# A hybrid diffusion layer on eight cores: recurrence gates one job up, shared table loads, the first turns one step up

## The chip, the cores and the metric

The kernel runs on all 8 cores of one Trainium2 chip. Each core has a TensorE (matmuls), a VectorE, a ScalarE, a GpSimd and a SyncE that issues most DMAs; each engine works through its own instruction list in order and waits on semaphores. The metric is device microseconds of the slowest core. Every core computes 128 of the 1024 latent tokens (a block of 8 rows by 16 columns of the grid) and, for what runs along the whole sequence, the whole sequence.

## The reference

One layer. The 1024 latent tokens (and 256 context tokens) are normalised and modulated, multiplied by one input projection, and the result is split over three mixers:

```python
p = h @ w_in                    # latents
pc = hc @ w_in                  # context
y_hy = hyena_mixer(p[..., :s1], ...)          # short convolution, then two FFT convolutions with gates
y_na = na_latent(q, k, v, k_ctx, v_ctx, rpb)  # windowed attention plus all context keys
y_lru = lru_mixer(p[..., s2:], pc[..., s2:])  # bidirectional gated linear recurrence
y = concat([y_hy, y_na, y_lru]) @ w_out
x = x + gt_m * rmsnorm(y)
x = x + gt_f * rmsnorm(swiglu(modulated(x)))
```

The recurrence, which the change is about, is computed for each of two directions:

```python
r = sigmoid(u @ wa + ba);  i = sigmoid(u @ wi + bi)
log_a = -LRU_C * r * softplus(-lam)
a = exp(log_a)
b = sqrt(-expm1(2 * log_a)) * (i * u)
h = scan(h = a * h + b)         # forwards, and backwards
```

## The kernel before

TensorE runs a list of **jobs**, numbered from 0 (`JOBS`, made by `schedule`). A job multiplies one feature tile (128 columns of `w_in`, as a high and a low part, w_hi and w_lo, three products) with tokens, and writes one of two PSUM banks (`j % 2`); a later job may use the bank once the earlier result was evacuated (semaphore `lfree`). Jobs 0 to 5 make the recurrence's input r (all 1280 tokens), jobs 6 to 13 the Hyena features h0 and h1 (two tiles each, every tile in two halves of 512 tokens). From job 14 on come the tiles for the core's own window: v0, g0, v1, g1, v2 and so on, where a split tile has a window job and a context job, and between them **adaLN jobs** (L2132) that multiply 1 MB of `ada_w` each. Between these jobs the tables `BETWEEN` and `AFTER` place the Hyena work: `turn` (transposes of a convolved channel tile, L2082), `fwd` (half of the first stage of the forward transform, L2098), `inner` and `inv`.

The recurrence has four **blocks** q = 0 to 3, called blocks 1 to 4 here (channel half q // 2, direction q % 2). For each, TensorE makes the gates (L2071, after the jobs in `GATES_AFTER`); ScalarE turns them with Tanh into l_r and l_i (`lru_gates`, L924), then runs Exp and Tanh (L931, L933) and a Sqrt (L936), for which another function table must be loaded, as it must be again for the next Tanh; VectorE combines them (`lru_input`, L1503 to L1505), scans (`lru_forward`, `lru_backward`) and, for blocks 2 and 4, adds both directions and picks the core's tokens (`lru_join`, L1522 to L1529). Blocks 1 and 3 share one set of buffers and blocks 2 and 4 the other, so ScalarE's gates of block 4 wait until VectorE has finished block 2's join:

```python
if q >= 2:
    act.wait_ge(l_done, q - 1)
```

`l_done` is counted up by the forward scan of block 1, the join of block 2, the forward scan of block 3 and the join of block 4. After block 4's join VectorE makes the four short convolutions (`short_conv`, L1554 to L1556); the first allows turn 0 on TensorE. Before that `own_input` (L1475) makes the core's own columns for the jobs of g, h2 and q.

Until job 13 the even jobs are evacuated by VectorE (`lat_out`, L1468) and the odd ones by ScalarE (L910); from `ACT_ONLY` on ScalarE evacuates all. ScalarE also makes w_hi (`lat_split`, L903) and GpSimd w_lo (`lat_rest`, L1166) for the next tile. SyncE loads the raw tiles; its load of tile v1 (`lat_raw`) waits until GpSimd's w_lo of tile v0 is made, and stands in its list ahead of the first loads of the adaLN weights (L688).

Of the kernel before, what the change touches and what calls it, by code (L numbers as in the profile page):

```python
# [22 lines left out]
ACT = mybir.ActivationFunctionType  # L23
# [86 lines left out]
BETWEEN = {("v", 1): [("turn", 0)], ("k", 0): [("turn", 2), ("turn", 3)], ("k", 2): [("inner",), ("fwd", 1, 0), ("fwd", 1, 1)]}  # L110
AFTER = {("v", 1): [("turn", 1)], ("g", 1): [("fwd", 0, 0), ("fwd", 0, 1)], ("q", 0): [("inv", 0), ("inv", 1)]}
# [13 lines left out]
GATES_AFTER = {7: 0, 8: 1, 10: 2, 11: 3}  # L125
ACT_ONLY = SEQ_JOBS
# [106 lines left out]
def program(nc, A, out):  # L233
    ctx = ExitStack()
    with ctx:
# [521 lines left out]
        def _(act):  # L757
# [169 lines left out]
            def lru_decay(q, acts):  # L927

                c, d, b = q // 2, q % 2, q % 2
                act.wait_ge(l_gate, q * 6 + 6)  # L930
                act.activation(l_a[b][:], l_r[b][:], ACT.Exp, scale=lam[:, 7, d * 2 + c:d * 2 + c + 1],  # L931
                               bias=lam[:, 7, d * 2 + c:d * 2 + c + 1])
                act.activation(l_r[b][:], l_r[b][:], ACT.Tanh, scale=lam[:, 2, d * 2 + c:d * 2 + c + 1],  # L933
                               bias=lam[:, 2, d * 2 + c:d * 2 + c + 1]).then_inc(l_act, 1)
                act.wait_ge(l_act, acts + 1)
                act.activation(l_r[b][:], l_r[b][:], ACT.Sqrt, scale=0.25).then_inc(l_act, 1)  # L936
# [49 lines left out]
            for what, *args in ORDER:  # L986
# [21 lines left out]
                if j == 9:  # L1008
                    lru_gates(1)
                if j == 11:  # L1010
                    lru_gates(2)
# [9 lines left out]
                if j == 7:  # L1021
                    lru_decay(0, 0)
                if j == 9:
                    lru_decay(1, 2)
                if j == 11:
                    lru_decay(2, 4)
                if j == 12:
                    lru_gates(3)
                    lru_decay(3, 6)
# [223 lines left out]
        def _(dve):  # L1253
# [253 lines left out]
            def lru_forward(q):  # L1507

                link(dve.tensor_tensor_scan(l_h[:], l_a[0][:], l_i[0][:], 0.0, ALU.mult, ALU.add))
                dve.nop().then_inc(l_done, 1)  # L1510
# [217 lines left out]
            def gate_own():  # L1728
# [8 lines left out]
                     8: lambda: (lru_input(0, 2), lru_forward(0)), 10: lambda: (lru_input(1, 4), lru_backward(1), lru_join(1)),  # L1737
                     12: lambda: (lru_input(2, 6), lru_forward(2))}
# [6 lines left out]
            lru_input(3, 8)  # L1745
# [611 lines left out]
```

## Time and profile before

| what | value |
|---|---|
| median of 3 runs | 538.47 us (530.96 to 571.31) |
| profiled execution | 537.6 us; span of its slowest core, core 4, 535.8 us |
| spans of the 8 cores | 519.2 to 535.8 us |
| TensorE busy on core 4 | 474.6 us (89%) |
| VectorE busy | 403.6 us (75%) |
| ScalarE busy | 268.8 us (50%) |
| GpSimd busy | 161.3 us (30%) |
| TensorE's share of the chain that ended last | 48% |
| VectorE's share of it | 26% |

The span runs from the first to the last instruction of a core. The profiled execution's time is 1.8 us longer than the slowest span. The busy shares are means over stages with different limits, so a change in one stage is read from that stage: its timeline (each instruction with its start, its duration and the idle time ahead of it) and the chain of work that ended last. Here the stage is that from the gates of block 2 to the end of the first Hyena transform, about 180 to 262 us on core 4.

### The profile page before, as it was taken

Reading aid. Unit: us, or ns where it says so; the run is one execution under the profiler, and the core shown is the slowest. Engines: PE = TensorE matmul, PEld = TensorE weight load, DVE = VectorE, ACT = ScalarE, POOL = GpSimd, SP = SyncE. Lnnn points to the kernel's source line nnn. Section 1 sums busy time; section 2 is a strip of 40 time slices with the busy share of each in tenths; the row PEclk is TensorE's granted clock in tenths of the full one; section 3 lists DMA queues with packets and bytes.
Section 4 is the critical chain, followed back from the end, with each engine's and each line's share of the span. In section 5 each row is a group of like instructions: output and inputs, shape, how many; then the busy total and the mean of one; then the engine's idle time right before and its main releaser. Section 6 shows DMA issues by size and latency. Waiting matters only on the chain.

```text
span 535.8 us, 6746 instructions; the slowest of 8 cores (519.2 to 535.8 us)
## 1 busy us (share of the span) xinstructions
PE 474.6 (89%) x2536; PEld 368.3 (69%) x2536; DVE 403.6 (75%) x547; ACT 268.8 (50%) x397; POOL 161.3 (30%) x91
## 2 busy tenths in 40 slices
PE   3399799999899999889999899868979499998994
PEld 0233568888796666777887687668867378877773
DVE  3789755786349666898799945991664869999996
ACT  1576287673333976613223013111568576875872
POOL 0274414765056221020100010000565225434541
PEclk9999699999899999989888788876878879999999
DMA  7599965744402101479988994520979999999941
GB/s 188 175 290 328 320 201 157 216 138 143 114 17 63 35 6 40 110 214 292 285 243 255 279 286 131 191 78 2 288 223 304 326 311 324 313 304 334 344 162 39
DMA packets 77483, 108.08 MB, mean 202 GB/s; under 512 B 4987, under 2 KB 51689, under 8 KB 77323
## 3 DMA queue, kind: packets, MB, share of 16 engines
q1 hardware_dynamic: 76323, 103.80, 62.8%
q10 hardware_dynamic: 1128, 3.85, 2.4%
q8 instruction: 20, 0.33, 0.3%
q14 instruction: 12, 0.10, 0.1%
HBM read 102.58 MB, written 4.73 MB: 200 GB/s over the span
## 4 chain that ended last, share of the span: by engine, by line
PE 48%; DVE 26%; DMA 7%; issue 4%; ACT 2%; SPq 2%; POOL 0%; DVEq 0%; ACTq 0%
DVE wb_lo L506 12%; PE ps L2055 11%; PE ps L2233 6%; PE ps L2058 6%; PE ps L2071 3%; DMA lrows<-larow 3%; PE ps L1936 3%; PE ps L2098 3%; PE ps L1923 2%; PE ps L1943 2%; DMA tb<-in_rpb_win 2%; PE ps L2132 2%; PE ps L2040 2%; PE ps L2110 2%; DMA xin_w<-in_x_win 2%
## 5 line engine op out<-in xcount | busy, mean ns | idle before, releaser
L506 DVE TENSOR_TENSOR wb_lo<-wb,wb_hi 128x1024 fp32r<-128x1024 f32 (+1 forms) x57 | 88.9, 1616 | 4.8 <-ACT wb_hi L1049 4.6
L506 POOL TENSOR_TENSOR wb_lo<-wb,wb_hi 128x1024 fp32r<-128x1024 f32 (+1 forms) x23 | 57.9, 2520 | 73.1 <-ACT wb_hi L1049 73.1
L1049 ACT ACTIVATE wb_hi<-wb 128x1024 fp32r<-128x1024 f32 (+1 forms) x80 | 73.0, 986 | 9.2 <-PE ps L2233 7.5
L1166 POOL TENSOR_TENSOR w_lo<-raw,w_hi 128x1024 fp32r<-128x1024 f32 x10 | 26.1, 2612 | 136.1 <-ACT w_hi L903 136.1
L2055 PE MATMUL ps<-ha_hi,w_hi 128*128 128x512 f32 (+3 forms) x176 | 63.2, 369 | 2.2 <-DVE p_xr L1468 1.9
L2055 PE MATMUL ps<-ha_lo,w_hi 128*128 128x512 f32 (+3 forms) x176 | 61.5, 359 | 0.0
L2055 PEld LDWEIGHTS ps<-ha_hi,w_hi 128*128 128x128 f32 x176 | 36.6, 208 | 12.3 <-issue 6.5
L2055 PEld LDWEIGHTS ps<-ha_lo,w_hi 128*128 128x128 f32 x176 | 36.7, 208 | 2.9
L2233 PE MATMUL ps<-wb_hi,h2T_hi 128*128 128x512 f32 (+1 forms) x96 | 36.8, 390 | 0.0
L2233 PE MATMUL ps<-wb_hi,h2T_lo 128*128 128x512 f32 (+1 forms) x96 | 36.4, 386 | 0.0
L2058 PE MATMUL ps<-ha_hi,w_lo 128*128 128x512 f32 (+3 forms) x176 | 35.7, 347 | 0.0
L2058 PEld LDWEIGHTS ps<-ha_hi,w_lo 128*128 128x128 f32 x176 | 29.8, 197 | 3.0
L1173 POOL TENSOR_TENSOR w_lo<-raw,w_hi 128x1024 fp32r<-128x1024 f32 x8 | 19.5, 2442 | 38.8 <-ACT w_hi L805 38.8
L1568 DVE TENSOR_TENSOR fx<-fx 128x512 f32<-128x512 f32 x50 | 30.4, 684 | 0.3
L983 ACT ACTIVATE larow<-ps 128x256 f32<-128x256 f32 x16 | 6.2, 385 | 47.0 <-DMA lrows<-larow 34.5
L2132 PE MATMUL ps<-lada,silp 128*32 128x256 f32 x256 | 20.3, 442 | 7.8 <-DMA lada<-in_ada_w 4.0
L2233 PE MATMUL ps<-wb_lo,h2T_hi 128*128 128x512 f32 (+1 forms) x96 | 22.8, 376 | 1.5 <-DVE wb_lo L506 1.5
L2055 PE MATMUL ps<-hw_hi,w_hi 128*128 128x384 f32 x64 | 23.9, 373 | 0.0
L2055 PE MATMUL ps<-hw_lo,w_hi 128*128 128x384 f32 x64 | 23.0, 360 | 0.0
L2058 PE MATMUL ps<-hw_hi,w_lo 128*128 128x384 f32 x64 | 14.9, 383 | 7.9 <-DVE w_lo L1686 7.9
L910 ACT ACTIVATE vT<-ps 128x384 f32<-128x384 f32 (+1 forms) x8 | 3.5, 438 | 35.6 <-PE ps L2058 35.6
L2233 PEld LDWEIGHTS ps<-wb_hi,h2T_hi 128*128 128x128 f32 x96 | 18.9, 197 | 3.6 <-issue 0.3
(295 smaller groups left out, 1118.1 us busy)
## 6 DMA issues: line engine op xcount, KB each, us to landing
wb<-in_ffn_w_gu SPq DMA_DIRECT2D x10, 2048.0 KB, 15.0
lada<-in_ada_w SPq DMA_DIRECT2D x32, 512.0 KB, 6.6
raw<-in_w_in SPq DMA_DIRECT2D x22, 512.0 KB, 6.6
wb<-in_ffn_w_down SPq DMA_DIRECT2D x5, 2048.0 KB, 11.7
ada<-in_ada_w SPq DMA_DIRECT2D x4, 2048.0 KB, 21.5
raw<-in_ktab SPq DMA_DIRECT2D x8, 512.0 KB, 6.9
spec<-kev SPq DMA_DIRECT2D x32, 128.0 KB, 2.3
kf<-spec SPq DMA_DIRECT2D x16, 256.0 KB, 6.0
```

Of the source, the lines that this page charges most:

```text
L506: engine.tensor_tensor(piece(i, p, wb_lo), piece(i, p, wb), piece(i, p, wb_hi).bitcast(F32), ALU.subtract).then_inc(signal, 1)
L1049: act.activation(piece(i, p, wb_hi), piece(i, p, wb), ACT.Copy).then_inc(wp_hi, 1)
L1166: pool.tensor_tensor(w_lo[:, b, :], raw[:, fi % 2, :], w_hi[:, b, :].bitcast(F32), ALU.subtract).then_inc(llo, 1)
L1173: pool.tensor_tensor(w_lo[:, n % 2, :], raw[:, n % 2, :], w_hi[:, n % 2, :].bitcast(F32), ALU.subtract).then_inc(klo, 1)
L1568: link.mark(dve.tensor_tensor(rows(out), rows(a), rows(b), op))
L1936: ins = pe.matmul(bank(k), w_hi[:, x, k * P:(k + 1) * P], eo_lo[:, k, r, :], start=False, stop=last and k in (TILE[4], TILE[7]))
L2055: pe.matmul(dst, w_hi[:, b, k * P:(k + 1) * P], x[:, k, a:z], start=k == 0 and n == 0, stop=False)
L2058: ins = pe.matmul(dst, w_lo[:, b, k * P:(k + 1) * P], hi[:, k, a:z], start=False, stop=k == KT - 1)
L2071: ins = pe.matmul(ps[ee, 2 + g * 3 + part, 0:w_], l_w[ee, g * 4 + d * 2 + c, :], l_u[c][ee, o0:o0 + w_], start=True, stop=True)
L2098: ins = pe.matmul(ps[:, 2 + (2 * i) % 6 + e, r * HY:(r + 1) * HY], tabs[part][:, 2 * (i % 2) + e, r, :], p_hy[:, 2 * o:2 * o + 2, b * P:(b ...
L2132: ins = pe.matmul(ps[32 * (k % 4):32 * (k % 4) + 32, j % 2, 0:MOD_W], silp[:, k, :], lada[n % 2][k // 4][:, k % 4, :], start=k < 4, stop=k ...
L2233: ins = pe.matmul(ps[:, banks[b], 0:width], left(k)[x], chunk(i, ring)[:, k, b * width:(b + 1) * width], start=first and k == lo == x == 0 ...
```

## The change

Five edits of one program:

- the gates of blocks 3 and 4 are made on TensorE after jobs 9 and 10, not 10 and 11;
- ScalarE takes the gates of blocks 3 and 4 at jobs 10 and 11, not 11 and 12, and the Sqrt becomes a step of its own (`lru_root`): those of blocks 3 and 4 both run after the Exp and Tanh of block 4;
- `ACT_ONLY` becomes 10, so that ScalarE evacuates jobs 10 and 12 too;
- VectorE runs blocks 1 to 4 without evacuations between them, and `own_input` after the input of block 4;
- turn 0 comes after g0's job instead of inside v1, turn 1 inside v1, the first half of the forward transform after v1, and only the second half after g1.

```diff
-BETWEEN = {("v", 1): [("turn", 0)], ("k", 0): [("turn", 2), ("turn", 3)], ...}
-AFTER = {("v", 1): [("turn", 1)], ("g", 1): [("fwd", 0, 0), ("fwd", 0, 1)], ...}
+BETWEEN = {("v", 1): [("turn", 1)], ("k", 0): [("turn", 2), ("turn", 3)], ...}
+AFTER = {("g", 0): [("turn", 0)], ("v", 1): [("fwd", 0, 0)], ("g", 1): [("fwd", 0, 1)], ...}
-GATES_AFTER = {7: 0, 8: 1, 10: 2, 11: 3}
-ACT_ONLY = SEQ_JOBS
+GATES_AFTER = {7: 0, 8: 1, 9: 2, 10: 3}
+ACT_ONLY = FIRST[FEATS.index(("h1", 0))]
...
-            def lru_decay(q, acts):
+            def lru_decay(q):
...
-                act.wait_ge(l_act, acts + 1)
-                act.activation(l_r[b][:], l_r[b][:], ACT.Sqrt, scale=0.25).then_inc(l_act, 1)
+            def lru_root(q, acts):
+                act.wait_ge(l_act, acts)
+                act.activation(l_r[q % 2][:], l_r[q % 2][:], ACT.Sqrt, scale=0.25).then_inc(l_act, 1)
...
+                if j == 10:
+                    lru_gates(2)
                 if j == 11:
-                    lru_gates(2)
+                    lru_gates(3)
...
+                if j == 10:
+                    lru_decay(2)
                 if j == 11:
-                    lru_decay(2, 4)
-                if j == 12:
-                    lru_gates(3)
-                    lru_decay(3, 6)
+                    lru_decay(3)
+                    lru_root(2, 6)
+                    lru_root(3, 7)
...
-                     8: lambda: (lru_input(0, 2), lru_forward(0)), 10: lambda: (lru_input(1, 4), lru_backward(1), lru_join(1)),
-                     12: lambda: (lru_input(2, 6), lru_forward(2))}
+                     8: lambda: (lru_input(0, 2), lru_forward(0), lru_input(1, 4), lru_backward(1), lru_join(1),
+                                 lru_input(2, 7), lru_forward(2), lru_input(3, 8))}
...
             own_input()
-            lru_input(3, 8)
             lru_backward(3)
```

ScalarE's list from block 3's Sqrt to block 4's Sqrt, before (l_r_129 belongs to blocks 1 and 3, l_r_130 and l_i_132 to blocks 2 and 4):

```order
L936 ACT_TABLE_LOAD
L936 ACTIVATE l_r_129<-l_r_129 128x1280
L903 ACTIVATE w_hi<-raw 128x1024
L924 ACT_TABLE_LOAD
L924 ACTIVATE l_r_130<-ps,hbias 128x256
L924 ACTIVATE l_r_130<-ps,hbias 128x512 x2
L924 ACTIVATE l_i_132<-ps,hbias 128x256
L924 ACTIVATE l_i_132<-ps,hbias 128x512 x2
L931 ACTIVATE l_a_128<-l_r_130,lam 128x1280
L933 ACTIVATE l_r_130<-l_r_130,lam 128x1280
L936 ACT_TABLE_LOAD
L936 ACTIVATE l_r_130<-l_r_130 128x1280
```

The same place in the change, with the semaphores that each instruction waits for (l_gp: gates made on TensorE, l_done: VectorE's scans and joins, ljob: a job is done):

```order
L924 ACTIVATE l_r_130<-ps,hbias 128x256 [waits l_gp,l_done]
L924 ACTIVATE l_r_130<-ps,hbias 128x512 [waits l_gp] x2
L924 ACTIVATE l_i_132<-ps,hbias 128x256 [waits l_gp]
L924 ACTIVATE l_i_132<-ps,hbias 128x512 [waits l_gp] x2
L910 ACTIVATE p_hy<-ps 128x512 [waits ljob]
L931 ACTIVATE l_a_128<-l_r_130,lam 128x1280 [waits l_gate]
L933 ACTIVATE l_r_130<-l_r_130,lam 128x1280
L939 ACT_TABLE_LOAD
L939 ACTIVATE l_r_129<-l_r_129 128x1280 [waits l_act]
L939 ACTIVATE l_r_130<-l_r_130 128x1280 [waits l_act]
L903 ACTIVATE w_hi<-raw 128x1024 [waits ljob,lraw_ld0]
L910 ACTIVATE p_hy<-ps 128x512 [waits ljob] x2
```

Block 3's Sqrt now stands behind block 4's gates, an evacuation, Exp and Tanh, two table loads are gone, and the w_hi of tile v0 (L903) stands behind both Sqrts.

TensorE's list from the end of g0's job (L2040) to the first transform (L2098), before (the rows of jobs' first two products are left out; L2082 are the turns, L2132 adaLN jobs):

```order
L2040 MATMUL ps<-xown_72,raw 128x128 x5
...
L2058 MATMUL ps<-hw_hi,w_lo 128x384 x8
L2082 MATMUL ps<-ident,conv 128x128 x8
L2132 MATMUL ps<-lada_149,silp 32x256 x4
L2132 MATMUL ps<-lada_150,silp 32x256 x4
...
L2058 MATMUL ps<-ha_hi,w_lo 128x256 x8
L2082 MATMUL ps<-ident,conv 128x128 x8
L2132 MATMUL ps<-lada_151,silp 32x256 x4
L2132 MATMUL ps<-lada_152,silp 32x256 x4
L2040 MATMUL ps<-xown_71,raw 128x128 x3
L2040 MATMUL ps<-xown_72,raw 128x128 x5
L2098 MATMUL ps<-p_hy,tabs_143 128x256 x8
L2098 MATMUL ps<-p_hy,tabs_144 128x256 x8
```

The same place in the change:

```order
L2047 MATMUL ps<-xown_72,raw 128x128 x5
L2089 MATMUL ps<-ident,conv 128x128 x8
...
L2089 MATMUL ps<-ident,conv 128x128 x8
L2139 MATMUL ps<-lada_149,silp 32x256 x4
L2139 MATMUL ps<-lada_150,silp 32x256 x4
...
L2105 MATMUL ps<-p_hy,tabs_143 128x256 x8
L2139 MATMUL ps<-lada_151,silp 32x256 x4
L2139 MATMUL ps<-lada_152,silp 32x256 x4
L2047 MATMUL ps<-xown_71,raw 128x128 x3
L2047 MATMUL ps<-xown_72,raw 128x128 x5
L2105 MATMUL ps<-p_hy,tabs_144 128x256 x8
```

The first turn now stands ahead of v1's window job, the second behind that job, and the first eight matmuls of the transform ahead of an adaLN job and g1's job.

## Rows read from the trace of the kernel before

**Rows 1.** core 4, the chain that ended last, 186 to 262: start, us, what.

```profile
215.87 0.69 DVE p_hy L1468
...
243.21 1.13 PE ps L2082 x8
```

**Rows 2.** core 4, VectorE timeline: start, us, instruction; brackets: idle ahead and releaser.

```profile
196.27 1.48 DVE L1503 SCALAR_TENSOR_TENSOR l_i<-l_i,l_u 128x1280 f32<-128x1280 f32 x1
197.78 3.52 DVE L1504 SCALAR_TENSOR_TENSOR l_i<-l_a,l_i 128x1280 f32<-128x1280 f32 x1
...
207.56 2.67 DVE L1529 SCALAR_TENSOR_TENSOR hown<-l_a,pick,hown 128x128 f32<-128x128 f32 x7
215.87 0.69 DVE L1468 TENSOR_SCALAR p_hy<-ps 128x512 f32<-128x512 f32 x1 [5.64 <-PE ps L2058]
216.48 1.48 DVE L1503 SCALAR_TENSOR_TENSOR l_i<-l_i,l_u 128x1280 f32<-128x1280 f32 x1
...
238.38 3.30 DVE L1555 SCALAR_TENSOR_TENSOR conv<-p_hy,colB,conv 128x1023 f32<-128x1023 f32 x1
```

**Rows 3.** core 4, ScalarE's timeline.

```profile
194.82 1.27 ACT L936 ACTIVATE l_r<-l_r 128x1280 f32<-128x1280 f32 x1
...
199.86 1.64 ACT L924 ACTIVATE l_i<-ps,hbias 128x256 f32<-128x256 f32 x3
...
206.26 1.45 ACT L931 ACTIVATE l_a<-l_r,lam 128x1280 f32<-128x1280 f32 x1
...
209.07 1.28 ACT L936 ACT_TABLE_LOAD   x1
210.36 1.28 ACT L936 ACTIVATE l_r<-l_r 128x1280 f32<-128x1280 f32 x1
211.54 1.04 ACT L903 ACTIVATE w_hi<-raw 128x1024 fp32r<-128x1024 f32 x1
...
213.89 1.63 ACT L924 ACTIVATE l_r<-ps,hbias 128x256 f32<-128x256 f32 x3
215.41 1.64 ACT L924 ACTIVATE l_i<-ps,hbias 128x256 f32<-128x256 f32 x3
```

**Rows 4.** core 4, GpSimd's timeline.

```profile
197.11 2.84 POOL L1166 TENSOR_TENSOR w_lo<-raw,w_hi 128x1024 fp32r<-128x1024 f32 x1 [12.48 <-ACT w_hi L903]
212.66 2.39 POOL L1166 TENSOR_TENSOR w_lo<-raw,w_hi 128x1024 fp32r<-128x1024 f32 x1 [12.70 <-ACT w_hi L903]
237.69 2.91 POOL L1166 TENSOR_TENSOR w_lo<-raw,w_hi 128x1024 fp32r<-128x1024 f32 x1 [22.64 <-ACT w_hi L903]
```

**Rows 5.** core 4, SyncE's timeline: the loads of the adaLN weights.

```profile
221.31 17.68 SPq L688 DMA_DIRECT2D lada<-in_ada_w  x8
```

**Rows 6.** core 4, TensorE's timeline.

```profile
229.51 1.93 PE L2132 MATMUL ps<-lada,silp 128*32 128x256 f32 x16 [4.05 <-DMA lada<-in_ada_w]
...
235.15 1.07 PE L2132 MATMUL ps<-lada,silp 128*32 128x256 f32 x16
...
237.96 0.42 PE L2055 MATMUL ps<-hw_hi,w_hi 128*128 128x384 f32 x1
...
243.21 1.13 PE L2082 MATMUL ps<-ident,conv 128*128 128x128 f32 x8 [0.81 <-DVEq L1557]
...
252.12 5.35 PE L2098 MATMUL ps<-p_hy,tabs 128*128 128x256 f32 x24
257.81 2.39 PE L2098 MATMUL ps<-p_hy,tabs 128*128 128x256 f32 x8 [0.34 <-DVEq L1581]
259.80 0.60 PE L2055 MATMUL ps<-hw_hi,w_hi 128*128 128x384 f32 x1
```

**Rows 7.** core 1, TensorE's first turn in the timeline.

```profile
236.66 1.95 PE L2082 MATMUL ps<-ident,conv 128*128 128x128 f32 x8 [4.87 <-DVEq L1557]
```

**Rows 8.** core 4, one stretch: us; busy PE, PEld, DVE, ACT, POOL; clock; DMA share; GB/s.

```profile
260.00:308.00 48.00, 45.30 (x337) 37.74 (x336) 45.77 (x81) 10.08 (x20) 0.00 (x0) 0.79 0.90 264
```

**Rows 9.** core 3, the same stretch.

```profile
260.00:308.00 48.00, 39.75 (x324) 32.95 (x323) 44.93 (x80) 9.39 (x19) 0.00 (x0) 0.91 0.90 262
```

More of the change, by code:

```diff
@@ L106, in schedule @@
     return out
-BETWEEN = {("v", 1): [("turn", 0)], ("k", 0): [("turn", 2), ("turn", 3)], ("k", 2): [("inner",), ("fwd", 1, 0), ("fwd", 1, 1)]}
-AFTER = {("v", 1): [("turn", 1)], ("g", 1): [("fwd", 0, 0), ("fwd", 0, 1)], ("q", 0): [("inv", 0), ("inv", 1)]}
+BETWEEN = {("v", 1): [("turn", 1)], ("k", 0): [("turn", 2), ("turn", 3)], ("k", 2): [("inner",), ("fwd", 1, 0), ("fwd", 1, 1)]}
+AFTER = {("g", 0): [("turn", 0)], ("v", 1): [("fwd", 0, 0)], ("g", 1): [("fwd", 0, 1)], ("q", 0): [("inv", 0), ("inv", 1)]}
 MODS_AFTER = {("v", 0): 1, ("v", 1): 1, ("v", 2): 1, ("h2", 0): 1, ("k", 0): 1, ("h2", 1): 1, ("k", 1): 1, ("q", 0): 1,
@@ L1021, in _ @@
                 if j == 7:
-                    lru_decay(0, 0)
+                    lru_decay(0)
+                    lru_root(0, 1)
                 if j == 9:
-                    lru_decay(1, 2)
+                    lru_decay(1)
+                    lru_root(1, 3)
+                if j == 10:
+                    lru_decay(2)
                 if j == 11:
-                    lru_decay(2, 4)
-                if j == 12:
-                    lru_gates(3)
-                    lru_decay(3, 6)
+                    lru_decay(3)
+                    lru_root(2, 6)
+                    lru_root(3, 7)
             act.wait_ge(ljob, len(JOBS))
```

## The prediction

> **What bounds the kernel now.** I read the chain of waits first, in the stretch that the change touches. From 190 to 216 us it follows TensorE through the jobs; at 215.87 it goes over to VectorE, which evacuates job 12 [rows 1], and stays on VectorE through blocks 3 and 4 of the recurrence and the first short convolution until turn 0 starts on TensorE at 243.21 [rows 1, 6]. So what starts VectorE's block 3 sets the time of turn 0, and VectorE's timeline says what that is now: the join of block 2 ends at 207.56 + 2.67 = 210.23, VectorE is idle for 5.64 until job 12 is done, evacuates it (0.69), and starts block 3 at 216.48 [rows 2]. The Sqrt of block 3, which block 3 also needs, had ended at 210.36 + 1.28 = 211.64 [rows 3]. The change removes the wait for job 12. The question is when the Sqrt of block 3 now ends.
>
> **Evacuations of jobs 10 and 12.** VectorE loses two of 0.69. The one of job 10 was worth nothing: block 2's first operation started at 196.27, and the Sqrt it needs ended at 194.82 + 1.27 = 196.09; the gain of 0.2 is lost at once, since the next operation is held by GpSimd until about 200 anyway (below). On ScalarE the two copies lie where it waits or behind both Sqrts; job 14 starts about 1 us later, which the wait for the adaLN weights behind it covers (4.05 now [rows 6]).
>
> **Block 3's Sqrt, the main term.** It now follows block 4's gates, and these wait for `l_done`, the join of block 2, because blocks 2 and 4 share buffers. That join still ends at 210.2. From there on ScalarE does: six gate activations, 213.89 to 215.41 + 1.64 = 217.05, so 3.16; an evacuation, about 0.6 (VectorE's takes 0.69); Exp and Tanh, 206.26 to 209.07, 2.81; the table load, 209.07 to 210.36, 1.29; the Sqrt, 1.28 [rows 3]. 210.2 + 3.2 + 0.6 + 2.8 + 1.3 + 1.3 = 219.4, and VectorE starts block 3 at 219.5 where it started at 216.48: **+3.0**. The two saved loads (2 x 1.29) lie in ScalarE time that nobody waits for. What queues behind the waiting gates on ScalarE is the evacuation of job 11 (needed by job 13 at about 216, in time), both Sqrts and the w_hi of tile v0.
>
> One rule bears on the loads. The row shows the Sqrt starting 1.29 after its load starts [rows 3]. The Trainium skill, "ScalarE: Activation LUTs", section "What ACT_TABLE_LOAD costs", puts a switch to another set at about 2.66 us, load and drain together. By it the Sqrt on this path would come 1.4 later and the sum below would be 10.2, not 8.8; the row has no such drain, and I go by the row.
>
> **GpSimd beside VectorE.** w_hi of tile v0 was made at 211.54 and GpSimd's w_lo ran at 212.66, while VectorE was idle [rows 3, 4]. Now w_hi stands behind both Sqrts: 219.4 + 1.3 + 1.0 = 221.7, so GpSimd starts as VectorE's second operation of block 3 runs. This is the pattern of 197.11: there an operation of 1280 columns that followed one under way took 3.52 and not 1.48 [rows 2, 4], 2.0 more. I take **+2.0** (ends: 0, if the operation next to it is not held, and 2.9, GpSimd's longest duration there [rows 4]). The w_lo of tile v1 hits the short convolution now, 3.30 for an operation of 1023 columns, also some 2.0 [rows 2, 4]. SyncE loads the raw tile v1, and behind it the adaLN weights, only when v0's w_lo is made: now at about 221.7 + 2.4 to 2.9 = 224.6, and with the raw tile's own issue the weights start at about 225.2, not 221.31 [rows 5]. TensorE's adaLN jobs and GpSimd's v1 move by the same 4, to about 241.7 to 244.5; VectorE, 5.0 late, then starts the convolution's second operation at 243.4 and is held 1.1, not 2.0: **-0.9** (ends -2.0 and +0.9). So turn 0 can start at 243.21 + 3.0 + 2.0 - 0.9 = 247.3, 4.1 later. `own_input` is only moved within VectorE's list; g0's job, at about 240, has it in time.
>
> **The turns one step up.** TensorE ends g0's job at 237.96 [rows 6], now about 4 later for the weights, at 242. There it now stands before turn 0 until 247.3: some 5 us of idle time, where it waited 0.81. v1's window job, 237.96 to 243.21 - 0.81 = 242.40, was done ahead of the turn and now comes behind it: **+4.4**. The first half of the transform no longer stands directly ahead of the second: its 32 matmuls took 259.80 - 252.12 = 7.68, and at the pace of the first 24 (5.35) they need 7.13, so **-0.5** of waits go [rows 6]. The long wait has one more price. After a wait of 4.05 the 16 matmuls of an adaLN job took 1.93 instead of 1.07 [rows 6], and on core 1 a turn behind a wait of 4.87 took 1.95 against 1.13 on core 4 [rows 6, 7]: about half the pace, as at the lower of the clock's two levels, 1.2 instead of 2.4 GHz, right behind idle time. On core 4 turn 0 now pays this too: **+0.8** (ends 0 and 2, if the job behind it starts slow as well).
>
> **Behind the transform.** From 260 to 308 TensorE is busy for 45.30 of 48 us and VectorE for 45.77 [rows 8]. Both are late by nearly the same, since VectorE's first stage waits for the second half of the transform, which now comes behind an adaLN job and g1's job. Nothing between them waits for a clock of its own; I carry the delay to the end in full.
>
> **Sum.** 3.0 + 2.0 - 0.9 + 4.4 - 0.5 + 0.8 = 8.8 us. Against the profiled execution, 537.6, this is 546.4; the median of the runs shown, 538.47, is 0.9 above that execution, and their fastest, 530.96, is 6.6 below it. I predict **546**.
>
> **The rivals.**
> - *The delay is partly given back.* TensorE has 2.70 us of idle time in 260 to 308 on core 4 [rows 8], and on core 3 8.25 [rows 9]; much of it is waiting for small transfers behind large ones. If these waits shrink because the queues had time to drain, or GpSimd misses VectorE, at most 2.7 or 2.0 goes: 541 to 544. For it: core 3. Against it: on core 4 both engines are nearly full.
> - *The transfers pile up.* The first filter spectra are asked for behind the adaLN job ahead of g1. Until v2's adaLN job there used to be g1's job and the whole transform; now only half the transform is left, 7.13 / 2 = 3.6 us less, while the DMA engines are already busy for 0.90 of the stretch [rows 8]. If their queue is never empty, those 3.6 us become a wait of the adaLN rows: 550. It decides against me if the queue is still full when the spectra are asked for; TensorE's long wait before turn 0 speaks for an emptied one.
> - *ScalarE does not wait for the join, and the change does what its order says.* Then block 3's Sqrt ends at 199.86 + 1.64 = 201.5 plus 0.6 + 2.8 + 3.2 + 0.6 + 2.8 + 1.3 + 1.3 = 214.1 [rows 3], and VectorE starts 2.3 earlier than now. Turn 0 would come at about 241 or, without GpSimd's second hit, 239; with the 4.4 less 0.5 behind it the whole is 536 to 540, not slower. For this the join of block 2 would have to end before 205, and it ends at 210.2 [rows 2] behind a Sqrt that the change does not move.
> - *The chain is off.* The delay of VectorE is as summed, but the 4.4 of v1's job disappear in VectorE's own time, since it has three more convolutions to make after turn 0 is allowed. Then about 4.4: 542, inside the first rival's range. Against it: VectorE's next work after the convolutions needs both halves of the transform, which stand behind that job.
>
> **How the numbers follow.** The sum as it stands, 544 to 548: 0.50. Partly given back, with the last rival, 540 to 544: 0.24. Transfers pile up, 548 to 552: 0.19. No wait for the join, 536 to 540: 0.05. Something else, 0.02. A measurement of this kernel tells about 2% from no change, 10.8 us, so slower by over 2% begins at 548.4: the pile-up and the upper edge of the sum, 0.22. Faster by over 2% would be under 526.8; no case reaches it, 0.02. The rest, 0.76, is within 2%. The range reaches from 534 (the lower cases, 540, less the 6 us by which the fastest run shown lies below the profiled one) to 554 (the pile-up with all of the clock's upper end).
>
> **What the profile after would show.** Right: ScalarE's gates of block 4 start within 0.3 us of the end of block 2's join, some 5 us after ScalarE had nothing to do; one table load between block 3's gates and block 4's Sqrt; VectorE's block 3 starts about 9 us after that join; SyncE's adaLN loads start 3 to 4 us after job 13; TensorE is idle 4 to 6 us ahead of turn 0 and runs it slowly. Wrong: block 3 starts within 5 us of the join (then the rival without the wait); the v2 job starts less than 5 us later than now against job 13 (then v1's job was free); or TensorE's idle time in the 48 us behind the transform changes by more than 2 us, up or down (then the transfers decide).

## The result and the profile after

The changed kernel took 546.23 us (median of 4 runs, 544.68 to 548.68), the kernel before, run beside it, 535.68; the ratio of the undisturbed runs is **1.0265, 95% interval 1.0215 to 1.0315**. It is slower, by about 14 us. (In some runs the cores of one die ran at a lower clock throughout; ratios leave these out, and where this text says how many undisturbed runs a kernel had, it means the others.) The shown trace is of a run of 547.42 us, whose slowest core is core 7 with a span of 545.6.

On ScalarE, core 7 (start, duration, instruction; in brackets the idle time ahead and what ended it), block 4's gates wait, and what follows them is block 3's Sqrt:

```profile
206.44 1.63 ACT L924 ACTIVATE l_r<-ps,hbias 128x256 f32<-128x256 f32 x3 [5.57 <-DVEq L1538]
...
212.79 1.28 ACT L939 ACT_TABLE_LOAD   x1
214.08 2.58 ACT L939 ACTIVATE l_r<-l_r 128x1280 f32<-128x1280 f32 x2
```

The gates start 0.09 us behind the end of block 2's join (203.68 + 2.67 = 206.35, next rows). One table load serves both Sqrts, and the first starts 1.29 behind the start of the load, as in [rows 3].

VectorE, core 7: the join, then block 3's three operations, later the picks of block 4's join; and GpSimd beside it:

```profile
203.68 2.67 DVE L1537 SCALAR_TENSOR_TENSOR hown<-l_a,pick,hown 128x128 f32<-128x128 f32 x7
215.39 1.49 DVE L1511 SCALAR_TENSOR_TENSOR l_i<-l_i,l_u 128x1280 f32<-128x1280 f32 x1 [9.04 <-ACT l_r L939]
216.91 1.49 DVE L1512 SCALAR_TENSOR_TENSOR l_i<-l_a,l_i 128x1280 f32<-128x1280 f32 x1
218.44 3.58 DVE L1513 TENSOR_TENSOR l_i<-l_i,l_r 128x1280 f32<-128x1280 f32 x1
...
235.63 4.64 DVE L1537 SCALAR_TENSOR_TENSOR hown<-l_a,pick,hown 128x128 f32<-128x128 f32 x7
```

```profile
217.69 2.98 POOL L1174 TENSOR_TENSOR w_lo<-raw,w_hi 128x1024 fp32r<-128x1024 f32 x1 [21.61 <-ACT w_hi L903]
236.97 2.38 POOL L1174 TENSOR_TENSOR w_lo<-raw,w_hi 128x1024 fp32r<-128x1024 f32 x1 [16.30 <-ACT w_hi L903]
```

Block 3 starts 9.04 us behind the join; that idle time was 5.64, and ended at job 12's evacuation, in [rows 2]. Two operations are stretched where GpSimd runs: the third of block 3 (3.58, alone 1.49) and the seven picks (4.64, in the join ahead 2.67).

TensorE, core 7: the first adaLN job, turn 0 behind its long wait, the end of v1's window job behind it, then the seventh adaLN job (n = 6, behind the window job of the first h2 tile), and a later one:

```profile
228.33 1.93 PE L2139 MATMUL ps<-lada,silp 128*32 128x256 f32 x16 [5.74 <-DMA lada<-in_ada_w]
...
244.07 1.94 PE L2089 MATMUL ps<-ident,conv 128*128 128x128 f32 x8 [6.60 <-DVEq L1565]
...
250.50 1.56 PE L2065 MATMUL ps<-hw_hi,w_lo 128*128 128x384 f32 x8
...
284.56 1.93 PE L2139 MATMUL ps<-lada,silp 128*32 128x256 f32 x16 [6.29 <-DMA lada<-in_ada_w]
...
313.61 1.07 PE L2139 MATMUL ps<-lada,silp 128*32 128x256 f32 x16 [2.48 <-DMA lada<-in_ada_w]
```

Turn 0 waits 6.60 where it waited 0.81 on core 4 [rows 6], and runs at half pace, 1.94 for 1.13. The job behind it ends at 250.50 + 1.56 = 252.06, 6.0 us after the turn; it took 4.4 before. The granted clock says why, in the page's windows of the same core (length; busy time and instructions of TensorE, its weight loads, VectorE, ScalarE, GpSimd; clock; DMA share; GB/s):

```profile
268.00:316.00 48.00, 38.07 (x321) 31.30 (x320) 42.89 (x77) 9.35 (x19) 0.00 (x0) 0.92 0.89 260
238.00:252.00 14.00, 7.92 (x33) 7.96 (x34) 12.35 (x12) 1.02 (x1) 1.34 (x1) 0.63 0.69 215
```

From 238 to 252, the wait and what follows it, the mean is 0.63, between the two levels of 1.2 and 2.4 GHz; while turn 0 runs, from 244 to 246, it is 0.50, the lower level. The other row is the stretch behind the transform, to be read against [rows 8]: TensorE is busy for 38.07 of 48 us and not for 45.30, at a higher clock and with the DMA engines as full. Its idle time is 9.9 us where it was 2.7. Not all of that is the change: at a clock of 0.79 TensorE needed longer for the same work (16 adaLN matmuls took up to 1.26 us in that stretch, and 1.07 ahead of it [rows 6]), and core 3 of the kernel before, at 0.91, already had 8.25 us idle [rows 9]. Over the 48 us behind each core's own transform the idle time, at the median of the cores in the table below, was 5.2 us in both traces of before and is 7.6 and 8.8 in the two of after. The two largest waits in the row of core 7 are the last two TensorE rows, 6.29 and 2.48, both for adaLN weights. The chain that ended last shows where such a wait comes from (start, length, what):

```profile
272.12 2.47 SPq L688
...
274.63 9.80 DMA lada<-in_ada_w
...
284.56 1.93 PE ps L2139 x16
...
302.34 11.13 DMA lada<-in_ada_w
```

and SyncE's list shows what lay ahead of those weights:

```profile
261.51 0.92 SPq L688 DMA_DIRECT2D lada<-in_ada_w  x2
...
263.98 6.69 SPq L675 DMA_DIRECT2D kf<-spec  x8
...
272.12 4.72 SPq L688 DMA_DIRECT2D lada<-in_ada_w  x2
```

The eight spectra loads (2 MB) start at 263.98. The next pair of adaLN weights, asked for right behind them, takes 4.72 to issue (0.92 for the pair ahead of the spectra) and its last packet comes 12.3 us after the first request. In the kernel before, core 4, the same requests on SyncE and the same seventh adaLN job on TensorE were:

```profile
252.72 8.17 SPq L675 DMA_DIRECT2D kf<-spec  x8
...
266.18 0.93 SPq L688 DMA_DIRECT2D lada<-in_ada_w  x2
```

```profile
273.87 1.26 PE L2132 MATMUL ps<-lada,silp 128*32 128x256 f32 x16 [0.56 <-ACT larow L983]
```

From the spectra's first request to that of the weights it was 13.46 us there, and is 8.14 now; on core 1, at nearly the same clock in both traces, it was 12.31 and is 8.25.

The weights are not the only thing that queues there. After each adaLN job ScalarE copies a row of sums (`larow`, L986) and SyncE sends it off (L698); ScalarE may not write the next row until the last one has left. On cores 0, 1, 3 and 6 the seventh adaLN job's wait, 5.0 to 6.9 us, ended with that copy, and not with the weights. ScalarE and TensorE on core 0:

```profile
289.74 0.38 ACT L986 ACTIVATE larow<-ps 128x256 f32<-128x256 f32 x1 [9.16 <-DMA lrows<-larow]
```

```profile
290.18 1.93 PE L2139 MATMUL ps<-lada,silp 128*32 128x256 f32 x16 [6.86 <-ACT larow L986]
```

**A table to place the loss.** Every kernel of this study has the same landmarks, so their distances from the first operation of VectorE's block 2 can be compared core by core. (Its start hardly moves with the change: 194.6 us at the median of the eight cores before, 194.4 after.) The numbers are medians in us, over the cores whose mean granted clock in that execution was 0.93 or more (4 to 8 of 8): VectorE's block 3; turn 0; end of the first transform; first inverse transform; end of the core. The last column is the stretch from the transform's end to the first inverse, with its smallest and largest core.

| kernel | block 3 | turn 0 | transform ends | inverse | end | transform to inverse |
|---|---|---|---|---|---|---|
| before, shown | 20.2 | 47.0 | 65.0 | 108.1 | 330.4 | 43.5 (43.0 to 50.5) |
| before, again | 20.2 | 47.0 | 64.7 | 109.7 | 332.1 | 45.8 (43.0 to 48.2) |
| after, shown | 23.1 | 51.8 | 74.2 | 121.5 | 342.7 | 48.9 (46.7 to 51.1) |
| after, again | 23.1 | 51.7 | 74.0 | 123.0 | 344.6 | 50.3 (43.1 to 51.2) |
| gates alone | 23.1 | 52.0 | 69.9 | 113.1 | 335.9 | 43.8 (43.0 to 45.3) |
| order alone | 20.2 | 46.9 | 68.9 | 119.4 | 339.1 | 49.9 (44.1 to 52.5) |
| order, spectra at v1 | 20.2 | 46.9 | 68.4 | 111.5 | 335.4 | 43.0 (43.0 to 46.9) |
| after, spectra at v1 | 23.1 | 51.8 | 74.3 | 117.3 | 339.6 | 43.0 (43.0 to 43.0) |
| after, w_hi between | 24.0 | 50.8 | 72.9 | 123.9 | 347.5 | 51.1 (44.4 to 52.8) |
| after, Sqrt first | 14.2 | 44.4 | 64.5 | 111.7 | 333.0 | 47.7 (45.6 to 52.0) |
| Sqrt first, spectra at v1 | 14.2 | 45.6 | 66.0 | 112.6 | 333.6 | 46.1 (44.8 to 47.6) |
| Sqrt first, spectra at v1, old order | 14.2 | 48.8 | 75.2 | 118.4 | 339.4 | 43.2 (43.0 to 43.6) |
| Sqrt first, spectra behind n = 4 | 14.2 | 44.9 | 65.6 | 113.0 | 333.8 | 46.9 (45.4 to 49.5) |

Before and after, in the shown traces: +4.8 to turn 0, +4.4 from there to the transform's end, +4.2 from there to the inverse, -1.1 behind it; 12.3 in all. (Each column is a median of its own, so that differences of columns and the last column differ by up to 1.6.)

### The profile page after: what moved, and what is told of

It reads as the page before. It is cut to its first block, busy times and chain, and to the rows that moved or that the text cites. A ratio compares the mean times of both kernels' runs of the same rounds, so it can differ in the third digit from the quotient of the medians.

```text
span 545.6 us, 6744 instructions; the slowest of 8 cores (529.8 to 545.6 us)
## 1 busy us (share of the span) xinstructions
PE 474.1 (87%) x2536; PEld 371.3 (68%) x2536; DVE 390.1 (71%) x545; ACT 267.1 (49%) x397; POOL 165.2 (30%) x91
## 4 chain that ended last, share of the span: by engine, by line
PE 53%; DVE 20%; DMA 8%; ACT 3%; issue 2%; SPq 2%; DVEq 0%; POOL 0%; ACTq 0%
PE ps L2240 15%; PE ps L2062 9%; DVE wb_lo L506 5%; PE ps L2065 5%; DMA lada<-in_ada_w 4%; PE ps L2105 3%; PE ps L1943 3%; PE ps L1930 2%; PE ps L1950 2%; DMA tb<-in_rpb_win 2%; PE ps L2139 2%; PE ps L2047 2%; DMA xin_w<-in_x_win 2%; PE ps L2078 2%; DVE fx L1576 1%
## 5 line engine op out<-in xcount | busy, mean ns | idle before, releaser
L506 POOL TENSOR_TENSOR wb_lo<-wb,wb_hi 128x1024 fp32r<-128x1024 f32 (+1 forms) x23 | 61.9, 2694 | 70.1 <-ACT wb_hi L1057 70.1
L506 DVE TENSOR_TENSOR wb_lo<-wb,wb_hi 128x1024 fp32r<-128x1024 f32 (+1 forms) x57 | 74.0, 1357 | 6.3 <-ACT wb_hi L1057 6.3
L2240 PE MATMUL ps<-wb_hi,h2T_hi 128*128 128x512 f32 (+1 forms) x96 | 38.7, 409 | 0.0
L2240 PE MATMUL ps<-wb_hi,h2T_lo 128*128 128x512 f32 (+1 forms) x96 | 38.3, 405 | 0.0
L986 ACT ACTIVATE larow<-ps 128x256 f32<-128x256 f32 x16 | 6.2, 385 | 46.6 <-DMA lrows<-larow 29.4
L2240 PE MATMUL ps<-wb_lo,h2T_hi 128*128 128x512 f32 (+1 forms) x96 | 24.0, 396 | 0.0
L2139 PEld LDWEIGHTS ps<-lada,silp 128*32 128x32 f32 x256 | 7.5, 117 | 22.5 <-issue 10.9
L2240 PEld LDWEIGHTS ps<-wb_hi,h2T_lo 128*128 128x128 f32 x96 | 20.2, 210 | 3.8 <-DVE h2T_lo L1851 0.4
L2240 PEld LDWEIGHTS ps<-wb_hi,h2T_hi 128*128 128x128 f32 x96 | 20.2, 210 | 3.6 <-issue 0.3
```

What stands on the lines that cost most here:

```text
L506: engine.tensor_tensor(piece(i, p, wb_lo), piece(i, p, wb), piece(i, p, wb_hi).bitcast(F32), ALU.subtract).then_inc(signal, 1)
L2139: ins = pe.matmul(ps[32 * (k % 4):32 * (k % 4) + 32, j % 2, 0:MOD_W], silp[:, k, :], lada[n % 2][k // 4][:, k % 4, :], start=k < 4, stop=k ...
L2240: ins = pe.matmul(ps[:, banks[b], 0:width], left(k)[x], chunk(i, ring)[:, k, b * width:(b + 1) * width], start=first and k == lo == x == 0 ...
```

## The experiments

The theory after the result had three parts: VectorE's block 3 comes late, v1's window job now stands behind turn 0, and adaLN weights queue behind the spectra. Its rivals were that one part is the whole, or that the waits are only other names for slack. (Where the expectations speak of v2's second adaLN job, or of the adaLN job in v2, the one that waits is the seventh, n = 6, one job later: its weights are asked for when n = 4, in v2, is done.)

**1. The order of steps alone (kernel before, with the change's two tables).**

```diff
-BETWEEN = {("v", 1): [("turn", 0)], ("k", 0): [("turn", 2), ("turn", 3)], ("k", 2): [("inner",), ("fwd", 1, 0), ("fwd", 1, 1)]}
-AFTER = {("v", 1): [("turn", 1)], ("g", 1): [("fwd", 0, 0), ("fwd", 0, 1)], ("q", 0): [("inv", 0), ("inv", 1)]}
+BETWEEN = {("v", 1): [("turn", 1)], ("k", 0): [("turn", 2), ("turn", 3)], ("k", 2): [("inner",), ("fwd", 1, 0), ("fwd", 1, 1)]}
+AFTER = {("g", 0): [("turn", 0)], ("v", 1): [("fwd", 0, 0)], ("g", 1): [("fwd", 0, 1)], ("q", 0): [("inv", 0), ("inv", 1)]}
```

> The kernel before with the change's order of steps on TensorE alone (turn 0 behind g0's job, turn 1 inside v1, the halves of the first transform behind v1 and g1); the recurrence and the evacuations stay. Theory (the change's cost has three parts: block 3 of the recurrence is late, v1's window job is now behind turn 0, and adaLN weights are asked for right behind the first spectra): here the second and third remain, 4.4 - 0.5 for the job, and a new wait for adaLN weights of some 3 us ahead of v2's second adaLN job: 5 to 8 us slower than the kernel before, ratio 1.009 to 1.015. Rival 1 (the placement is free, VectorE's convolutions cover v1's job): ratio 1.000 to 1.004. Rival 2 (the placement is nearly the whole loss): ratio over 1.018.

Measured: ratio 1.0102 (1.001 to 1.0194). The interval touches the ranges of both rivals, so the trace has to tell them apart. Turn 0 stays at 46.9, the transform ends 3.9 to 4.2 later, and the stretch behind it grows from 43.5 or 45.8 to 49.9. TensorE's timeline, core 2, has turn 0 behind its wait and the same seventh adaLN job:

```profile
243.15 1.94 PE L2082 MATMUL ps<-ident,conv 128*128 128x128 f32 x8 [3.27 <-DVEq L1557]
...
283.29 1.93 PE L2132 MATMUL ps<-lada,silp 128*32 128x256 f32 x16 [7.10 <-DMA lada<-in_ada_w]
...
312.55 1.07 PE L2132 MATMUL ps<-lada,silp 128*32 128x256 f32 x16 [1.85 <-DMA lada<-in_ada_w]
```

The wait of 7.10 exists without the late gates. The placement makes the pile-up, and it was larger than the 3 us expected of it. (On six of the eight cores this wait, too, ended with ScalarE's copy of a row.)

**2. The gates alone (the diff above in reverse, on the changed kernel).**

> The changed kernel with the order of steps on TensorE put back to that of before: gates one job up, shared table loads, ScalarE evacuating the last half features. Theory: block 3 still starts 9 us behind the join of block 2 and GpSimd still meets it, so turn 0 is about 4 us late, but v1's job is done ahead of it and the spectra are asked for as early as before: 4 to 5 us slower than the kernel before, ratio 1.007 to 1.010, and no wait for adaLN weights over 3 us behind the first transform. Rival 1 (the wait for weights comes from SyncE's late start of the adaLN loads and not from the spectra): the wait of some 6 us stays, ratio 1.013 to 1.018. Rival 2 (TensorE's own adaLN wait covers the late turn): ratio 1.000 to 1.003.

Measured: ratio 1.0001 (0.9938 to 1.0064). In the table the middle core is 3.8 to 5.5 later at its end, all of it from turn 0, as the theory had it; the time of the slowest core hardly shows it. TensorE's timeline, core 5, the core with the longest span: the turn is late, but v1's job is done ahead of it, so it waits 1.08 and runs at full pace; the adaLN waits behind are all small:

```profile
247.03 1.12 PE L2089 MATMUL ps<-ident,conv 128*128 128x128 f32 x8 [1.08 <-DVEq L1565]
...
275.41 1.07 PE L2139 MATMUL ps<-lada,silp 128*32 128x256 f32 x16 [0.38 <-DMA lada<-in_ada_w]
...
298.97 1.07 PE L2139 MATMUL ps<-lada,silp 128*32 128x256 f32 x16 [1.37 <-DMA lada<-in_ada_w]
```

The stretch behind the transform is 43.0 to 45.3 on every core, where before it was 43.0 to 50.5. A likely reading, which no run isolates, is that the later transform gives the queues time, and the core that would have waited longest gains there what it lost at turn 0. So rival 2's number came out, though not by its mechanism, and rival 1 fell. The theory's own ratio, 1.007 to 1.010, lies outside the interval.

**3. The changed kernel, first spectra asked for at v1.**

```diff
-            loads = {("g", 0): lambda: tables("ftab", 0), ("v", 2): lambda: fft_filter(0), ("k", 1): lambda: tables("itab", 2),
+            loads = {("g", 0): lambda: tables("ftab", 0), ("v", 1): lambda: fft_filter(0), ("k", 1): lambda: tables("itab", 2),
```

> The changed kernel with one edit: SyncE asks for the first filter spectra at v1 and not at v2, right behind the forward tables, so that they move while TensorE works on v1. Theory (a pile-up: adaLN weights of the job in v2 stand behind 2 MB of spectra in the queues): the wait of 6.3 us ahead of that adaLN job falls under 2 us, and the time falls by 3 to 6 us against the changed kernel, to 540 to 543. Rival 1 (the queues are full all along, so the wait only moves to an earlier or later adaLN job): the sum of the waits for adaLN weights from 215 to 345 us stays within 3 us, and the time within 2 us of the changed kernel's. Rival 2 (VectorE sets the end behind the transform, and the wait is slack): the wait goes and the time stays.

Measured: ratio 1.0127 (1.0059 to 1.0195) to the kernel before, where the change had 1.0265; the median of all ten runs is 542.83. Nothing ahead of the transform moves, and the stretch behind it is 43.0 on every core. What TensorE waited for on core 6, the slowest, from 260 to 322 (engine, line, releaser: us in all, times, longest):

```profile
PE ps L2117 <- DVEq L1617: 1.7, 1, 1.7
PE ps L2139 <- DMA lada<-in_ada_w: 1.1, 2, 0.7
PE ps L2139 <- ACT larow L986: 0.8, 1, 0.8
```

On core 7 of the changed kernel, from 255 to 320, the wait for adaLN weights (`lada`) was 9.4 in three waits. The two intervals do not overlap: the pile-up is a cost of its own, 7.4 us by the ratios (1.0265 - 1.0127, times 536), 3 to 5 us on the middle core of the table, and moving one request takes it away. Both rivals fell.

**4. The order alone, with the spectra at v1 (the diffs of 1 and 3, on the kernel before).**

> The kernel before with the change's order of steps on TensorE (as in the run of that order alone) and the first spectra asked for at v1. It tells the order's own price from that of the weights behind the spectra. Theory (the order costs 2 to 3 us by itself, the rest of its 5 is the wait for weights ahead of v2's second adaLN job): that adaLN job starts 3 to 4 us after the one ahead of it, not 7.6 to 10.4; first inverse at 110 to 112, not 113 to 121; ratio 1.003 to 1.006. Rival (the 4.4 us of v1's window job weigh in full): first inverse at 114 to 116, ratio 1.008 to 1.012.

Measured: only one undisturbed run, 537.54 beside 535.88 for the kernel before, so no interval. The trace carries the verdict: the seventh adaLN job starts 3.1 to 3.2 us behind the sixth, and the inverse comes at 111.5, 1.8 to 3.4 behind the kernel before. The order itself costs the 3.5 us at the transform's end; the rest of its loss was the wait behind the spectra, about half of it at the end of the core (339.1 to 335.4, where the kernel before has 330.4 and 332.1). The rival's 114 fell.

**5. Block 3's Sqrt ahead of block 4's gates, in the changed kernel.**

```diff
                 if j == 10:
                     lru_decay(2)
+                    lru_root(2, 5)
                 if j == 11:
                     lru_decay(3)
-                    lru_root(2, 6)
                     lru_root(3, 7)
```

VectorE's block 3 waits for `l_act` 6 and not 7.

> The changed kernel with block 3's Sqrt directly behind block 3's Exp and Tanh, ahead of block 4's gates (one more pair of table loads). Theory: block 3's Sqrt no longer waits for the join of block 2; VectorE starts block 3 within 1 us of that join, 8 to 9 us earlier than in the changed kernel and 5 to 6 earlier than before the change; turn 0 then waits for g0's job instead, at about 238 where it is at 244; time 5 to 7 us below the changed kernel, 539 to 542. Rival (behind turn 0 the adaLN weights set TensorE's pace): block 3 starts as early, but the waits for weights grow by as much, and the time is within 2 us of the changed kernel's.

Measured: ratio 1.0008 (0.9961 to 1.0056), 539.09 at the median. VectorE, core 0, the last pick of block 2's join and block 3, and TensorE's turn 0 and seventh adaLN job on the same core:

```profile
208.54 2.68 DVE L1537 SCALAR_TENSOR_TENSOR hown<-l_a,pick,hown 128x128 f32<-128x128 f32 x7
211.37 1.49 DVE L1511 SCALAR_TENSOR_TENSOR l_i<-l_i,l_u 128x1280 f32<-128x1280 f32 x1 [0.15 <-DVE hown L1537]
```

```profile
243.44 1.04 PE L2089 MATMUL ps<-ident,conv 128*128 128x128 f32 x8
...
283.16 1.94 PE L2139 MATMUL ps<-lada,silp 128*32 128x256 f32 x16 [8.29 <-ACT larow L986]
```

Block 3 follows the join at once, 8.9 earlier than in the changed kernel; turn 0 is 7.4 earlier, waits for nothing and runs at full pace, and the transform ends 9.7 earlier, all at the median of the table: the late Sqrt was the cause of the late turn, and with it of the slow one. By the ratios the time falls by 13.8 us, where 5 to 7 were expected; the medians of all runs, 539.09 and 546.23, are 7.1 apart. The rival fell. But block 3 now also starts 6.0 us earlier than in the kernel before, so more is taken away than the change's delay, and still the kernel is no faster than that one: the pile-up stays (8.29, here through ScalarE's row).

**6. The w_hi of tile v0 between block 4's gates and its Exp.**

```diff
-                elif 6 <= j == FIRST[fi] and fi + 1 in SPLIT:
+                elif 6 <= j == FIRST[fi] and fi + 1 in SPLIT and j != 12:
                     lat_split(fi + 1)
...
                 if j == 11:
+                    lat_split(6)
                     lru_decay(3)
```

> The changed kernel with one edit on ScalarE: the w_hi of tile v0 is made between block 4's gates and its Exp, not behind both Sqrts, so that GpSimd's w_lo runs while VectorE still waits. It takes the collision (priced at +2.0) and SyncE's late adaLN loads away and leaves the wait for the join. Theory: block 3 starts 24.1 us behind block 2 (23.07 in the changed kernel, and 1.0 for the w_hi ahead of the Sqrt); its third operation takes 1.5 us and not 3.6; block 4's start moves from 32.7 to 31.6 to 31.7 us behind block 2; the first adaLN job of the window features starts 3 us earlier, at 32 to 36 where it was at 36 to 39; turn 0 comes 0 to 2 us earlier, and the time stays within 3 us of the changed kernel's, since the wait for weights behind the spectra is untouched. Rival 1 (GpSimd did not hold that operation; something else stretched it): it takes 3.5 again. Rival 2 (the late adaLN loads are what made the pile-up): the wait ahead of v2's second adaLN job shrinks under 3 us and the time falls by 5.

Measured: ratio 1.0234 (1.0173 to 1.0296), within the 3 us of the changed kernel's that the theory allowed. VectorE and GpSimd, core 0:

```profile
219.59 1.49 DVE L1512 SCALAR_TENSOR_TENSOR l_i<-l_i,l_u 128x1280 f32<-128x1280 f32 x1 [9.99 <-ACT l_r L939]
...
222.64 1.49 DVE L1514 TENSOR_TENSOR l_i<-l_i,l_r 128x1280 f32<-128x1280 f32 x1
...
227.14 1.49 DVE L1512 SCALAR_TENSOR_TENSOR l_i<-l_i,l_u 128x1280 f32<-128x1280 f32 x1
...
233.06 2.84 DVE L1524 TENSOR_TENSOR_SCAN l_r<-l_a,l_i 128x256 f32<-128x256 f32 x1
```

```profile
214.36 2.40 POOL L1175 TENSOR_TENSOR w_lo<-raw,w_hi 128x1024 fp32r<-128x1024 f32 x1 [15.04 <-ACT w_hi L903]
232.70 2.65 POOL L1175 TENSOR_TENSOR w_lo<-raw,w_hi 128x1024 fp32r<-128x1024 f32 x1 [15.94 <-ACT w_hi L903]
```

The third operation takes 1.49 with GpSimd out of its way, block 4 starts 31.6 behind block 2's 195.57, and turn 0 comes 1.0 earlier. So the stretched operation was GpSimd's doing: rival 1 fell. The first adaLN job starts 4 to 6 us earlier, at 32.5 in the middle, and the stretch behind the transform is as long as ever: rival 2 fell too. GpSimd's next w_lo, earlier now, meets a scan instead, 2.84 for 0.69 in the block ahead.

**7. The changed kernel once more, and the kernel before once more.**

> The changed kernel once more, beside the kernels that it is compared with. Gates alone took 1.000 and the order on TensorE alone 1.010 of the kernel before, the change 1.0265. If the parts only add up, this run is at 1.010 to 1.013. If they meet (a turn 0 that is 5 us late has v1's job behind it, which it had ahead of it in the run with the gates alone), it stays at 1.02 to 1.03. By the distances in the traces (from block 2's first operation on VectorE to the first inverse: 123 us against 110 before, 113 with the gates alone, 120 with the order alone) the second is the likelier.

> The kernel before once more, for a trace whose cores all run at the same clock: the shown one has cores 4 to 7 with 7 to 10 us more behind block 2 than cores 0 to 2. If that is this execution's own, the distance from block 2's first operation on VectorE to the first inverse is 107 to 109 us on most cores and to the end 327 to 332; if the kernel's, 112 and 337 on cores 4 to 7 again.

Measured: one undisturbed run each, 546.4 and 533.75 (the first beside one of 529.68 of the kernel before). So nothing can be read from these times on whether the parts add. The distances of the two traces repeat the shown ones within 2 us, and by them the parts do add on the middle core: against the mean of the two traces of before (331.3), the gates alone end 4.6 later, the order alone 7.8, the change 12.4. The times of experiments 1 and 2, +5.4 and 0.0, add to less than the 14 measured; the upper ends of their intervals, 10.4 and 3.4, come to 13.8. Whether the times add stays open. Cores 4 to 7 of the kernel before had the inverse at 108.4 to 112.5 this time: a part of the spread is the kernel's own, the DMA waits of each core.

**8. The kernel before, spectra at v1 (the diff of 3).**

> The kernel before with one edit: the first filter spectra asked for at v1, not at v2. Theory (the adaLN weights stand behind the spectra in that kernel too, where two adaLN jobs in v2 and h2 start 3 to 8 us after the ones ahead of them): 1 to 4 us faster than the kernel before, ratio 0.993 to 0.998. Rival (in the order of before the spectra move beside the transform, where nothing else is asked for, and asked for earlier they meet the adaLN weights of v1): no change or slower, 1.000 to 1.006.

Measured: two undisturbed runs, 538.58 and 535.6, beside one of 529.68; too few to say more than that no gain shows. In the trace of its four undisturbed cores the stretch behind the transform is 43.1, but the transform ends at 67.1 and not 65: what is saved behind it is lost ahead.

**9. Both remedies, in three arrangements.** The diffs of 5 and 3 on the changed kernel; the same with the tables of before; and the diff of 5 with the spectra in a third place, their entry taken out of `loads`:

```diff
                     if 0 < n <= MODS:
                         row_move(n - 1)
+                    if n == 2:
+                        fft_filter(0)
```

> The changed kernel with both edits that were made apart: block 3's Sqrt ahead of block 4's gates, and the first spectra asked for at v1. Theory (they act in different stretches, so they add): turn 0 at 44 to 47 us behind block 2's first operation as with the Sqrt alone, the first inverse at some 109 to 112 where the spectra alone gave 117 and the Sqrt alone 110 to 119; 5 to 7 us below the spectra alone: ratio to the kernel before 0.996 to 1.003. Rival (with the earlier turn the transfers set the pace): ratio 1.000 to 1.008, first inverse at 114 or later.

> As the last one, with the order of steps on TensorE of before. Theory (v1's window job costs nothing where it stands ahead of a turn that waits anyway): turn 0 at about 45 to 47, the first half of the transform 10 behind it and not 10 to 12, first inverse at 105 to 109; 2 to 5 us faster than the kernel before, ratio 0.990 to 0.997. Rival (the order of steps is worth nothing once turn 0 is early, since TensorE then waits for nothing ahead of it): the same as the last one within 1 us.

> The changed kernel with block 3's Sqrt ahead of block 4's gates, and the first spectra asked for behind the weights of the fifth adaLN job (n = 4), between the two places tried: at v1 they stood ahead of the raw tile of v2 and of those weights, and the transform or v2 waited; at v2 they stood ahead of the weights of n = 6. Theory: neither waits by more than 2 us, the first inverse comes at 106 to 110 us behind block 2's first operation, and the time is 2 to 5 us below the kernel before, ratio 0.990 to 0.997. Rival (the queues are full from 240 to 280 us in any order, and each order only chooses who waits): first inverse at 110 to 116 on most cores, ratio 0.998 to 1.006.

Measured, one undisturbed run each: 536.99, 541.6 and 533.7 (the last beside 535.88 for the kernel before, the first two beside 529.68). No version is shown to beat the kernel before. The theories of adding gains fell: the inverse comes at 112.6, 118.4 and 113.0, not at 105 to 112. With the Sqrt first and the change's order turn 0 is 1 to 3 us earlier than before the change, and the transfers then set the pace: each place for the spectra chooses who waits, as the last expectation's rival said. The old order with the spectra at v1 shows it best. ScalarE, SyncE, VectorE and TensorE on core 1:

```profile
256.86 0.38 ACT L986 ACTIVATE larow<-ps 128x256 f32<-128x256 f32 x1 [10.49 <-DMA lrows<-larow]
```

```profile
236.82 6.32 SPq L675 DMA_DIRECT2D kf<-spec  x8
...
248.62 1.12 SPq L698 DMA_DIRECT2D lrows<-larow  x1
```

```profile
258.87 2.48 DVE L1586 TENSOR_TENSOR fx<-ps,fx 128x512 f32<-128x512 f32 x4 [9.99 <-ACT fx L949]
```

```profile
260.87 3.53 PE L2105 MATMUL ps<-p_hy,tabs 128*128 128x256 f32 x8 [7.40 <-DVEq L1589]
```

A row of adaLN sums, one DMA that takes 0.52 us to issue at the median of the 16 in this trace and 1.12 here, stands behind the spectra and the weights in SyncE's queue. ScalarE may not write the next row until it has left, and waits 10.49; behind it in ScalarE's list are the copies that VectorE's first stage needs (9.99 idle), and TensorE's second half waits 7.40 for that stage.

## Why the prediction came out as it did

The time, 546.23, is on the forecast of 546; the difference that stands behind it is not. The sum said +8.8 on a profiled execution of 537.6; the runs of the kernel before beside the changed one had a median of 535.68, and the ratio sets the undisturbed ones at 532 (546.23 / 1.0265). A base some 5 us too high and a sum some 5 us too low cancelled; that the time agrees is luck. By the measured difference the case "slower by over 2%" came true, which had 0.22.

- **Block 3's Sqrt, +3.0: held.** 23.1 - 20.2 = 2.9 on every core. The chain was the one written down, gate by gate, and experiment 5 takes it away. On the table load, the row showed no drain and was followed; after the change the Sqrt again starts 1.29 behind its load. By the Trainium skill's "ScalarE: Activation LUTs", "What ACT_TABLE_LOAD costs", with its 2.66 us, block 3 would have come at 24.5; the trace does not agree with that on this path.
- **GpSimd, +2.0: held.** GpSimd started as the second operation of block 3 ran, and the third was held, by 3.58 - 1.49 = 2.09; experiment 6 shows that GpSimd was the holder. That VectorE and GpSimd share a port pair as an exclusive lock, in the Trainium skill's "SBUF — State Buffer", "SBUF: two separate sides", agrees: the held operation ended 1.35 behind the end of GpSimd's, about its own length (1.49) after it.
- **v1's w_lo, -0.9: missed.** It met the picks of block 4's join on core 7 and cost 4.64 - 2.67 = 2.0, in full, as it had cost the convolution before; on cores 0, 2, 5 and 6 it met the convolution's third operation, 3.24 for 1.28, in full as well. Turn 0 came +4.8 and not +4.1.
- **v1's job behind turn 0, +4.4 - 0.5 + 0.8 = 4.7: near it in the median (+4.4), but the term for the low clock was a third of what core 7 paid.** The turn lost 0.8, and v1's job behind it took 6.0 for 4.4, another 1.6: 2.4 together, above the term's upper end of 2. In the kernel before, five of the eight cores already had a slow turn (1.46 us or more; core 1 in [rows 7]), and five have one after, so at the median this term adds little. TensorE's wait ahead of the turn, forecast at 4 to 6, was 0.6 to 7.0 over the cores.
- **"I carry the delay to the end in full": the step that failed.** The stretch behind the transform grew from 43.5 and 45.8 to 48.9 and 50.3, and the sum had nothing for it. The mechanism was the second rival's, with 0.19 and 3.6 us. Its half transform of 3.6 us was the right lever, though too small: the distance shrank by 4.1 us on core 1 and by 5.3 between the two slowest cores. What waited was the rows on four cores, as that rival said, and the next weights on the other four; these took 4.72 to issue and 9.80 to land behind 2 MB on the slowest core, and the wait was 6.29. The clue stood in [rows 8]: a DMA share of 0.90 in that stretch, with nothing to absorb a request that comes 3.6 us nearer. The sign that was named for this, TensorE's idle time changing by over 2 us, is there: 7.6 and 8.8 for 5.2 at the median (the 9.9 for 2.7 between the slowest cores has the clock in it).
- **The long wait before turn 0 as an emptied queue:** the reason given against the pile-up. It fell; the spectra are asked for 20 us after that turn, behind two more pairs of weights and a raw tile.
- **The other rivals.** ScalarE did wait for the join (gates 0.09 behind it). v1's job was not free. Of the delay 1.1 was given back, behind the inverse.

With the spectra out of the way the changed kernel stands at 1.0127 (+6.8 us), near the sum's 8.8 (the interval is 3.2 to 10.5), and the rest of 1.0265 is the pile-up.

## What to carry to other kernels

Before two operations are made to share a table load, ask what the second one waits for: the first now inherits that wait, here 9 us behind a join for two loads of 1.3 that nobody waited for. Where a step moves towards a large transfer, count what is requested next in the same queue; here, with the DMA engines 0.9 busy, 4 to 5 us of lost distance came back as waits of 4 to 7 us, and not at the step that was moved. And set a forecast of a difference against a base of several runs, since one profiled execution can be off by as much as the change.

## What the runs showed of the hardware

A transfer of a few kilobytes can stop three engines. In the old order with the Sqrt first and the spectra at v1, a row of sums of 4 KB, sent off behind the spectra and a pair of weights, held ScalarE for 10.49 us, and with it VectorE (9.99) and TensorE (7.40). The Trainium skill's "DMA: Bandwidth & Descriptors", "Queues, rings and completion order", says that each DMA engine takes the descriptors of a ring in their order, and the trace agrees: the row's transfer was issued at 248.62, behind 2 MB of spectra and 1 MB of weights in the same queue, and ScalarE went on at 256.86.

A scan is held by GpSimd as well: 128 x 256 took 2.84 beside GpSimd's w_lo and 0.69 without, about as much more as the 2.09 of an operation of five times its length.
